# Attention scores of a hybrid decoder step in 64 by 64 pieces of the TensorE array

**Trace summary.** One profiled execution on the slowest core, in us unless ns is written; L12 is line 12 of the kernel. 1 busy time (PEld: TensorE's weight loads), 2 busy tenths in 40 slices (PEclk: granted clock), 3 DMA queues, 4 the chain that ended last, 5 costly groups with the idle time before them and its releaser, 6 DMA issues. The chain is left out here.

```text
span 2887.6 us, 45749 instructions
## 1 busy us (share of the span) xinstructions
PE 2792.6 (97%) x16302; PEld 2708.1 (94%) x16302; DVE 1696.0 (59%) x2706; ACT 1156.3 (40%) x2051; POOL 410.1 (14%) x569
## 2 busy tenths in 40 slices
PE   8999998999999979989969999999999999999997
PEld 8999997999999979989869999999999999999997
DVE  7111115666666666545677788778877764453443
ACT  6000003444444442234355455454555544344332
POOL 1555101111111113300000001000111110100001
PEclk9999999999999989999979999999999999999999
DMA  7777223333333374533544445444344445444342
GB/s 248 253 256 257 104 79 98 98 94 93 93 96 93 85 267 162 199 133 131 209 153 171 163 156 189 156 164 169 127 176 159 160 155 192 138 160 154 113 146 84
DMA packets 225315, 442.86 MB, mean 153 GB/s; under 512 B 22896, under 2 KB 178864, under 8 KB 211120
## 3 DMA queue, kind: packets, MB, share of 16 engines
q1 hardware_dynamic: 214896, 393.53, 39.4%
q0 software_dynamic: 6336, 46.14, 4.4%
q10 hardware_dynamic: 3984, 1.91, 0.2%
HBM read 321.18 MB, written 121.48 MB: 153 GB/s over the span
## 5 line engine op out<-in xcount | busy, mean ns | idle before, releaser
L339 PE MATMUL bank<-x_hi_ffn,pair_hi_ffn 128*128 128x346 f32 (+1 forms) x1848 | 596.4, 323 | 9.5 <-DVE x_lo_ffn L326 5.1
L340 PE MATMUL bank<-x_hi_ffn,pair_lo_ffn 128*128 128x346 f32 (+1 forms) x1848 | 595.2, 322 | 0.0
L341 PE MATMUL bank<-x_lo_ffn,pair_hi_ffn 128*128 128x346 f32 (+1 forms) x1848 | 594.7, 322 | 0.0
L137 PE MATMUL bank<-h_hi_sb,w_hi_sb 128*128 128x416 f32 x1360 | 490.7, 361 | 11.8 <-DVE w_lo_sb L177 8.7
L139 PE MATMUL bank<-h_lo_sb,w_hi_sb 128*128 128x416 f32 x1360 | 478.1, 352 | 0.0
L138 PE MATMUL bank<-h_hi_sb,w_lo_sb 128*128 128x416 f32 x1360 | 478.0, 351 | 0.0
L268 ACT ACTIVATE pair_hi_ffn<-pair_raw 128x512 fp32r<-128x512 f32 x448 | 280.5, 627 | 270.0 <-PE bank L341 269.7
L339 PEld LDWEIGHTS bank<-x_hi_ffn,pair_hi_ffn 128*128 128x128 f32 x1848 | 350.0, 189 | 12.0 <-DVE x_lo_ffn L326 6.3
L272 DVE TENSOR_TENSOR pair_lo_ffn<-pair_raw,pair_hi_ffn 128x512 fp32r<-128x512 f32 x448 | 307.1, 689 | 78.5 <-ACT pair_hi_ffn L268 64.3
L340 PEld LDWEIGHTS bank<-x_hi_ffn,pair_lo_ffn 128*128 128x128 f32 x1848 | 349.5, 189 | 0.0
L341 PEld LDWEIGHTS bank<-x_lo_ffn,pair_hi_ffn 128*128 128x128 f32 x1848 | 349.0, 189 | 0.0
(11 more groups left out here) (297 smaller groups left out, 4297.0 us busy)
## 6 DMA issues: line engine op xcount, KB each, us to landing
pair_raw<-w_ffn_sums SPq DMA_DIRECT2D x64, 1024.0 KB, 6.6
pair_raw<-w_ffn_in SPq DMA_DIRECT2D x64, 768.0 KB, 4.4
z<-z_stage_sb SPq DMA_DIRECT2D x175, 208.0 KB, 1.9
w_raw_out<-w_ffn_out SPq DMA_DIRECT2D x60, 512.0 KB, 3.2
src_raw_out<-act SPq DMA_DIRECT2D x55, 416.0 KB, 4.2
x_pre<-w_ffn_in POOLq DMA_DIRECT2D x22, 1024.0 KB, 5.6
w_ffn_sums<-x_pre POOLq DMA_DIRECT2D x22, 1024.0 KB, 4.6
w_raw_sb<-w_in SPq DMA_DIRECT2D x35, 512.0 KB, 3.9
```

What stands on the lines that cost most here:

```text
L137: pe.matmul(out, w_hi, x_hi, start=first, stop=False)
L339: pe.matmul(out, w_hi, x_hi, start=k == 0 and q < 4, stop=False, skip_group_check=True)
L340: pe.matmul(out, w_lo, x_hi, start=False, stop=False, skip_group_check=True)
L341: last = pe.matmul(out, w_hi, x_lo, start=False, stop=k == 3, skip_group_check=True)
```

**Old kernel.**

- median of 3 executions: 2891.11 us (2890.26 to 2892.32)
- profiled execution: 2889.42 us, span 2887.6 us
- TensorE matmul busy: 2792.6 us (97%)
- TensorE weight load busy: 2708.1 us (94%)
- VectorE busy: 1696.0 us (59%)
- ScalarE busy: 1156.3 us (40%)
- GpSimd busy: 410.1 us (14%)
- attention windows, 516 to 975 us of the span: TensorE 456.51 of 459.00 us, granted clock 1.00

**Task.**

```python
# sliding window, 8 query heads on 2 key heads of 64, window 128
s = jnp.einsum('...qkgd,...skd->...kgqs', q, k) * (SWA_HD ** -0.5)
mask = (rel >= 0) & (rel < WINDOW) & valid        # rel = t - s
s = jnp.where(mask, s + bias, -jnp.inf)
...
# linear attention, 4 heads of 64 by 128, in chunks of 64 tokens
b = jnp.cumsum(lc, axis=2)
inter = jnp.einsum('bhcd,bhdv->bhcv', qc * jnp.exp(b), S)
att = jnp.einsum('bhid,bhjd,bhijd->bhij', qc, kc, decay)   # decay is 0 for j > i
out = inter + jnp.einsum('bhij,bhjv->bhiv', att, vc)
```

**Change tried.** The window's scores become eight matmuls per half, each 64 rows (one key head) by 64 queries by 192 keys, at the four 64 by 64 tile positions of the array. A group of 64 queries skips the 64 keys that its mask excludes; those parts of the banks are cleared once at the start (the bias masks them). The linear scores become eight matmuls of 64 rows by 64 keys by 64 queries, within chunks alone, the two heads of a tile in the two banks `b_att` and `b_o`; `qz` holds no zeros any more and is written by one VectorE instruction over 128 partitions. As `b_o` is now written earlier, TensorE waits for `gla_out_ready` of the window before ahead of it. The order on TensorE changes too: the transpose of the window's values stands directly before `scores(0)`, the linear scores stand after the transposes of the keys, and one group of the projection stands before `scores(1)`.

```diff
-        qz, qez = sb("q_centred", [P, 2, 2, P]), sb("q_start", [P, 2, 2, P])
+        qz, qez = sb("q_centred", [P, 2, P]), sb("q_start", [P, 2, 2, P])
...
+        b_lin = (b_att, b_o)
...
-                for t, e in ((0, e1),):
-                    for hh in range(2):
-                        rows = slice(hh * HALF, (hh + 1) * HALF)
-                        last = v.scalar_tensor_tensor(qz[rows, :, hh], gla[rows, 0:2], DK ** -0.5,
-                                                      e[rows].rearrange("p (t c) -> p t c", t=2), ALU.mult, ALU.mult)
-                last.then_inc(S["qz_ready"].sem, 1)
+                v.scalar_tensor_tensor(qz[:], gla[:, 0:2], DK ** -0.5, e1[:].rearrange("p (t c) -> p t c", t=2), ALU.mult, ALU.mult
+                                       ).then_inc(S["qz_ready"].sem, 1)
...
                 for hh in range(4):
-                    last = v.copy_predicated(att[:, hh], causal[:].bitcast(I32), b_att[:, hh * P:(hh + 1) * P])
+                    last = v.copy_predicated(att[:, hh], causal[:].bitcast(I32), b_lin[hh % 2][:, (hh // 2) * P:(hh // 2 + 1) * P])
...
+            for bank in b_s:
+                v.memset(bank[:], 0.0).then_inc(S["scores_cleared"].sem, 1)
...
             def scores(half, i):
 
+
                 for t in range(2):
-                    for kv in range(2):
-                        rows = slice(kv * HALF, (kv + 1) * HALF)
-                        last = mm(b_s[kv][:, t * 256:(t + 1) * 256], swa[rows, 2 * half + t], k_win[rows], start=True, stop=True,
-                                  tile_position=(kv * HALF, 0))
+                    for q in range(2):
+                        for kv in range(2):
+                            rows, queries = slice(kv * HALF, (kv + 1) * HALF), slice(q * HALF, (q + 1) * HALF)
+                            last = mm(b_s[kv][queries, t * 256 + q * HALF:t * 256 + q * HALF + 192], swa[rows, 2 * half + t, queries],
+                                      k_win[rows, q * HALF:q * HALF + 192], start=True, stop=True, tile_position=(kv * HALF, q * HALF))
...
-                nc.tensor.transpose(b_w[:, 0:P], swa[:, 5], ident[:]).then_inc(S["vb_turned"].sem, 1)
                 if isinstance(i, int) and i == 0:
                     pe.wait_ge(S["zeroed"].sem, S["zeroed"].count(9))
+                    pe.wait_ge(S["scores_cleared"].sem, S["scores_cleared"].count(2))
                 pe.wait_ge(S["k_win_ready"].sem, S["k_win_ready"].count(i + 1))
...
+                nc.tensor.transpose(b_w[:, 0:P], swa[:, 5], ident[:]).then_inc(S["vb_turned"].sem, 1)
                 scores(0, i)
-                gemm(i, pair, slot, 0)
+                gemm(i, pair, slot, PARTS[0], PARTS[1])
...
-                for t in range(2):
-                    last = mm(b_att[:, t * 2 * P:(t + 1) * 2 * P], kt[:, t], qz[:, t].rearrange("p h c -> p (h c)"), start=True, stop=True)
-                last.then_inc(S["att_full"].sem, 1)
...
+                if (due := S["gla_out_ready"].count(i)) is not None:
+                    pe.wait_ge(S["gla_out_ready"].sem, due)
                 for t in range(2):
                     last = nc.tensor.transpose(b_m[:, (2 + t) * P:(3 + t) * P], gla[:, 2 + t], ident[:])
                 last.then_inc(S["kd_turned"].sem, 1)
-                gemm(i, pair, slot, 1)
+
+                for t in range(2):
+                    for c in range(2):
+                        for hh in range(2):
+                            rows, chunk = slice(hh * HALF, (hh + 1) * HALF), slice(c * CH, (c + 1) * CH)
+                            last = mm(b_lin[hh][chunk, t * P + c * CH:t * P + (c + 1) * CH], kt[rows, t, chunk], qz[rows, t, chunk],
+                                      start=True, stop=True, tile_position=(hh * HALF, c * CH))
+                last.then_inc(S["att_full"].sem, 1)
+                gemm(i, pair, slot, PARTS[1], PARTS[2])
...
+                        gemm(i, pair, slot, PARTS[2], PARTS[2] + 1)
                         scores(1, i)
-                        gemm(i, pair, slot, 2)
+                        gemm(i, pair, slot, PARTS[2] + 1, PARTS[3])
```

More of the change, by code:

```diff
@@ L1095, in _, with gemm @@
             mm = nc.tensor.matmul
-            def gemm(i, pair, slot, part):
-                for group in range(PARTS[part], PARTS[part + 1]):
+            def gemm(i, pair, slot, start, end):
+                for group in range(start, end):
                     b, k = group // KD, group % KD
@@ L1208, in body @@
                     last.then_inc(S["o_full" if c else "inter0_done"].sem, 1)
-                gemm(i, pair, slot, 3)
+                gemm(i, pair, slot, PARTS[3], PARTS[4])
                 pe.wait_ge(S["o_square_low"].sem, S["o_square_low"].count(i + 1))
@@ L1213, in body @@
                 turn_p(1, i)
-                gemm(i, pair, slot, 4)
+                gemm(i, pair, slot, PARTS[4], PARTS[5])
                 pe.wait_ge(S["ow0_read"].sem, S["ow0_read"].count(i + 1))
```

**Outcome.** The kernel now needs 0.65% less time.

The changed kernel takes 2871.50 us (median of 6, 2869.34 to 2874.11), the kernel before 2890.59 us beside it (median of 6, 2888.60 to 2892.32). The ratio is 0.9935 with a 95% interval of 0.9925 to 0.9945: 19.1 us faster, where 3 us were forecast.

A forecast was written before the change was run, and what follows sets the result against it. TensorE was taken to bound the stage, so only its own time counted. Two branches held about equally likely, +3 us and -8 us, gave -3 us: 2888 us, 8 in 10 between 2880 and 2897.

The forecast's parts named there:

- the weight loads for the limit on the pace of the small matmuls: TensorE's window's and linear scores: 64-column-weight matmuls do not go below 64 to 67 ns a record, the weight load setting the pace.
- the wait: TensorE in a middle window: no idle time beyond 0.19 us; no gain was put on removing it.
- one 3 us slower: TensorE's scores: at 64 ns a record, -1.3 us window's scores, +2.7 us linear scores, +1.6 us switching; about equally likely.
- one 8 us faster: TensorE's scores: loads of different row halves overlap, 40 ns a record plus 0.2 us fill, -8 us; about equally likely.
- a cost of switching: TensorE's extra projection break and switch around the linear scores: 0.1 us a window, +1.6 us.
- the one branch: Window's scores at 64 ns a record: a half stays at 1.03 us, 32 x -0.04 = -1.3 us; about equally likely.
- The second branch: Overlapping loads on TensorE: window's scores 0.84 us a half, linear scores 0.7 us, -8 us in all; about equally likely.
- the better branch: Linear scores on TensorE with overlapping loads: 0.7 us, -0.16 us a window; about equally likely.
- VectorE's shorter product: VectorE loses one of two 0.89 us products; claimed not to move TensorE.
- the new wait for the normalised output of the window before: TensorE's new wait: met ten microseconds early (730.5 against 741 us), so TensorE is not moved.

**Why the prediction missed.**

The forecast was 2888 us, 3 us faster, in a range of 2880 to 2897 us; the kernel took 2871.5 us, 19.1 us faster (ratio 0.9935, interval 0.9925 to 0.9945). TensorE bounds the attention windows, and its time fell by 1.24 us in each of sixteen windows. The main cause is that TensorE streams fewer columns through each tile of the array (8.3 + 3.6 us), and that a wait which TensorE had brought on itself is gone (7.1 us); together that is 19.0 us, where the attention phase fell by 18.9 us. In the terms of the prediction, two steps failed: it took the weight loads for the limit on the pace of the small matmuls, and it gave no price to the wait. Its forecast was the mean of two branches, one 3 us slower and one 8 us faster. Against that mean, 16 us were missing: about 7 for the wait, 4 for the window's scores, 3.6 for the linear scores, and 1.6 for a cost of switching that it put on top and that no sum shows.

**The window's scores: 8.3 us, where 1.3 us was the one branch and 7.4 us the other.** The prediction took the pace of today's matmuls with 64 weight columns, 64 to 67 ns a record (an fp32 matmul leaves two records), for a limit set by the weight load, and gave that half the weight. That step failed. With the new window's scores alone in the kernel before, the attention phase fell by those 8.3 us and the whole kernel by 5.1 us (2885.8 against 2890.9 us; the rest of the program was 5.4 us longer in the profiled execution, which stays open). And with the same 64 columns on all 128 rows but only 64 streamed columns, sixteen records took 0.66 us, 41 ns each.

The tiled blocks measured here fit one rule: the records that each tile of the array gets, times the streamed columns at 1.2 columns a nanosecond, plus 0.17 to 0.23 us, which is called the fill here. The rate is half the 2.4 GHz that was granted, and it comes from a run: 64 more columns in each of the four records of a tile (all 256 keys instead of 192) made a half of the scores 0.21 us longer. So a record of 256 columns streams 0.213 us. The old scores had four records of 256 columns on each row half: 0.85 + 0.21 = 1.06 us. The blocks that misled had eight records of 128 columns on each column half: 0.85 us again, plus 0.17 and 0.22, which gives 1.02 and 1.07 us. The new scores have four records of 192 columns on each quadrant: 0.64 + 0.17 = 0.81 us. In all these blocks every tile gets the same number of records; uneven ones were not measured.

The second branch came near the size here (0.84 us a half), and that was luck. It priced each of the sixteen records at an assumed 40 ns, as overlapping loads, plus 0.2 us, and not by its streams. The linear scores have sixteen records too and would have been 0.84 us by the same price; the prediction put 0.70 us for them without a reason, and they took 0.39 us, 24 ns a record. The prediction had worked out the streams alone, 0.64 us and 0.21 us, and these plus one fill were the right sum.

What the rule also says, and a run shows: four quadrants do not make these scores faster by themselves. With all 256 keys on the quadrants a half took 1.02 us against 1.06 us in the old form, and the whole kernel 2877.0 us. The gain comes from the keys left out, which the 64-query pieces make possible.

The Trainium skill (TensorE: Matmul & The Clock Gate, "LDWEIGHTS (loading the stationary operand)") gives P / 1.2 ns for a load of P weight columns, which is an estimate of 53 ns for 64. The 41 ns a record on all 128 rows lie below that, so the figure is no floor on the pace of these fp32 records. The same page of the Trainium skill ("The mechanism") says that loads overlap running matmuls only where the row group differs. The sixteen records in two column halves share their row group. Their load records run from 698.78 to 699.37 us and their matmul records from 698.78 to 699.51 us, beside each other, and the whole took 0.66 us where the streams alone, one after the other, would be 16 x 0.053 = 0.85 us. Here the measurement differs and decides.

**The order of two transposes: 7.1 us in the attention phase, not in the prediction at all.** The prediction named a 0.19 us wait in each window and put no price on it. It was worth 0.46 us: the wait's row gives the time in which no matmul was running, but by the starts the matmul came 0.36 us late and the next one 0.10 us later still. It was a wait of TensorE for itself: ScalarE empties a projection bank only after four exponentials, these only after it has copied the turned keys, and TensorE turned the keys behind the linear scores. In the diff the transposes move ahead of them. With this move alone in the kernel before, the time fell from 2890.4 to 2883.0 us (ratio 0.9975, interval 0.9965 to 0.9984) and the wait was gone. The move is in the diff, and the prediction does not speak of it.

**The linear scores: 3.6 us in the attention phase, where a loss of 2.7 us was one branch and a gain of 2.6 us the other.** With the old linear scores put back in the changed kernel the whole time was 5.6 us longer between the medians; the six executions of the changed kernel themselves spread over 4.8 us, so the figure of the phase is the better one. The pieces take 0.39 us where 0.70 us was the better branch: four records of 64 columns on each quadrant, 0.21 us, and 0.18 us of fill. Of the 0.47 us gained there 0.17 us goes back, since the transposes ahead of them now take 0.31 us to the next start instead of 0.14; with the first projection matmul behind them the block gains 0.28 us a window over the old linear form in the same order.

**Right:** TensorE is the bound; VectorE's shorter product is worth nothing (alone it gave 2891.1 us against 2890.4 us, ratio 1.0003, interval 0.9994 to 1.0012, and the wait stayed); the new wait for the normalised output of the window before never shows. **Wrong, small:** the extra break in the projection and the switch around the linear scores were put at 0.1 us a window together, on top. The break costs nothing that shows: state matmuls and the broken-off projection group take 0.36 + 0.75 us to the scores, where the state matmuls alone took 0.54 us and three projection matmuls at 0.19 us take 0.57 us. The switch may be in the 0.17 us at the transposes, which the 0.28 us above already holds; no run separates it.

**What to carry to other kernels.**

Cost a group of small matmuls per tile of the array, not per record: the records of one tile times their streaming time, plus one fill that the nearest rows show; a pace per record read from blocks that happen to have equal streams is no floor. Splitting the same matmuls over four tiles instead of two gave 0.04 us of 1.06 here, and leaving out a quarter of their columns gave 0.21 us, so ask first which columns a finer tile lets you leave out. On the engine that bounds, measure each small wait by the starts around it, and follow it back through the other engine: if it ends at an instruction of the bounding engine itself, moving that one earlier can be worth the whole wait. Here 0.46 us in each of sixteen windows made some 7 us.

**What the runs showed of the hardware.**

- With 64 streamed columns, fp32 records with weights of 64 columns went at 41 ns each with the fill included over all 128 rows (0.66 us for sixteen), and at 24 ns each on four quadrants (0.39 us for sixteen).
- The fill of a group of tiled fp32 matmuls, its time from start to start less the streams of one tile, was much the same for every tile shape: 0.17 to 0.18 us on quadrants, 0.21 us on row halves, 0.17 to 0.23 us on column halves.
- The two centred products of VectorE took 0.89 us each on 64 partitions with 256 columns, and the one that replaces them 0.90 us on 128; a product of the same shape in the same window takes 0.42 us (the first row below holds two of them). The slow ones run beside products of GpSimd. Kernel before, VectorE, then GpSimd:

```profile
706.36 0.85 DVE L1029 SCALAR_TENSOR_TENSOR q_start_sb<-gla_z_sb,exp_start_sb 64x256 f32<-64x256 f32 x2
```

```profile
702.89 0.74 POOL L843 TENSOR_TENSOR k_centred_sb<-gla_z_sb,decay_sb 128x256 f32<-128x256 f32 x1 [5.00 <-ACT decay_sb L888]
703.77 0.73 POOL L847 TENSOR_TENSOR gla_z_sb<-gla_z_sb,decay_sb 128x256 f32<-128x256 f32 x1
```

  VectorE's two slow products (703.01 to 704.79) run beside these for most of their time. The Trainium skill (GPSIMD Engine Reference, "1. Specifications") says that GpSimd shares its SBUF interfaces with VectorE's instructions of two SBUF inputs; the times agree with it, but no run here took one of the two away.
